# Two of the three early loads of the output projection's weights move behind the last four value units

## The chip, the cores and the metric

The kernel runs on one core of a Trainium2 chip. The metric is the device time of one execution in microseconds (us), the median of several runs. A profiled execution gives, beside its time, a trace of every instruction on the engines: TensorE (PE, with its weight loads PEld), VectorE (DVE), ScalarE (ACT), GpSimd (POOL) and SyncE (SP), which here issues the transfers, and of the 16 DMA engines that carry them out.

## What is computed

One inference step of a decoder trunk of two layers, on 512 new prompt tokens and 8 x 4 sample tokens (544 in all), with 1024 channels:

```
x += 0.5 * SwiGLU(RMSNorm(x))
z = RMSNorm(x) @ w_in          # split among convolution, pooling and sparse attention with an indexer
x += concat(y_conv, y_pool, y_attn) @ w_o
x += 0.5 * SwiGLU(RMSNorm(x))
```

For the samples the attention reads keys and values out of paged caches of 1024 positions (`cache_k`, `cache_v`, eight pages of 128 positions for each of eight sequences). A query keeps at most 256 keys, by the indexer's scores; here this is done with a mask over all keys. All data is 32-bit float.

## The kernel before

**Products.** A weight tile of 128 x 1024 floats (512 KB) is loaded into one of three buffers `raw`, by unit number modulo 3 (`load`, L405, on SP's queue). ACT copies it to the rounded type as `w_hi` (`hi`, L571), POOL subtracts to get `w_lo` (`lo`, L882), and TensorE makes three products for every tile (L1418). A load waits until the unit three before it has been split. The unit numbers of the output projection's eight tiles are 28 to 35.

**The sample attention's stage.** It runs in steps s = 0 to 26, an order that every engine follows in its own written-out loop. A key unit (steps 0 to 15) and a value unit (steps 11 to 26; v = s - 11) are each four cache pages of 256 KB. SP issues them one by one at L472, after a `value_load` of the page's number from SBUF (L469) where it wasn't kept from the keys. On TensorE `values(v)` (L1773) waits for all four pages of its unit, in the order v = 0 to 15. Pages of `v` 12 to 15 take buffers that value units 8, 7, 10 and 9 have left (`VSLOT`), so their issue waits for those units' products.

**Prompt attention in the same steps.** "Ticks" t = 0 to 17 are spread over the steps by `TICK_AT`: step 19 has t = 14, 21 has 15, 22 has 16 and 24 has 17; 20, 23, 25 and 26 have none. In a step with a tick, TensorE transposes the probabilities of group t - 2 (L1804), then, after `values`, makes that group's output (`prompt_values`, L1815). `prompt_values(m)` waits for both transposes to be emptied from PSUM: the even one by ACT (L796, `PTm_0`), the odd one by DVE (L1273).

**ACT's order in the last steps** is what the loop writes down:

- step 21: the output of group 12 (L803), `PT13_0`, exponentials (L826), then `hi_o(28)`
- step 22: group 13's output, `PT14_0`, exponentials
- step 23: `hi_o(29)` and nothing else
- step 24: group 14's output, then `PT15_0`
- behind the loop: group 15's output, the rounded copies of the attention channels (L849, L851), then `hi_o(30)` to `hi_o(35)`

**TensorE's order behind the loop:** the first half of the first projection tile (24 matmuls, needs unit 28 split), the samples' own outputs (L1785), the first half of the second tile (needs unit 29 split), then the rest.

**SP's order around the change:** pages of value units 5 to 11, the wait for `PN1` (a transpose at step 18), the loads 28, 29 and 30, pages of value units 12 to 15, the loads 31 to 35, the weights of the second feed-forward.

Of the kernel before, what the change touches and what calls it, by code (L numbers as in the profile page):

```python
# [31 lines left out]
P = 128  # L32
# [153 lines left out]
def trunk(nc, a):  # L186

    ctx = ExitStack()
    with ctx:
# [172 lines left out]
        def hold(eng, who, s, v):  # L362

            eng.wait_ge(s, v)
            eng.sem_inc(passed[who], 1)
# [3 lines left out]
        def unit0(l, ph):  # L369
            return l * U_LAYER + (0, U_FFN, U_FFN + U_MIX)[ph]  # L370

        def tile0(l, ph):
            return l * T_LAYER + T_START + (0, T_FFN, T_FFN + T_MIX)[ph]
# [4 lines left out]
        def T(l, name):  # L378

            return tile0(l, 1) + MIX_NO[name] + 1  # L380
# [20 lines left out]
        def _(sp):  # L401
            def load(l, ph, i, c, dst, src):

                hold(sp, "sp", units_split, unit0(l, ph) + 6 * i + c + 1)
                sp.dma_start(dst, src).then_inc(loaded[c % 3], 16)  # L405

            def k_rows(c):
                return raw[:, c % 3, :].rearrange("p (k n) -> p k n", k=KC)
# [6 lines left out]
            def ffn(l, f):  # L415
                ph = 2 * f
                gate, up = (a[f'ffn{f + 1}_{n}'].rearrange("l (k p) f -> l p k f", p=P) for n in ('gate', 'up'))
                down = a[f'ffn{f + 1}_down']

                def gate_up(i, j, c0):  # L420
                    for n, w in enumerate((gate, gate, up, up)):
                        load(l, ph, j, c0 + n, k_rows(c0 + n), w[l, :, :, ds(i * 256 + P * (n % 2), P)])

                def down_rows(i, j, c0):
                    for m in range(2):
                        load(l, ph, j, c0 + m, raw[:, (c0 + m) % 3, :], down[l, ds(i * 256 + m * P, P), :])

                gate_up(0, 0, 0)
                if f == 0:

                    with sp.Fori(0, DB) as j:
                        gate_up(j + 1, j, 4)
                        hold(sp, "sp", tiles, tile0(l, 0) + 1)
                        index_pages(l, j, range(0, NPG // 2))
                        if l == 0:
                            hold(sp, "sp", tp_done, 3)
                            sp.dma_start(a['scratch'][:, ds(16 * j, 16), :], tp_sb[:, :].unsqueeze(1).to_broadcast([NH, 16, NTP])).then_inc(s_scr, 16)
                        down_rows(j, j, 8)
                        index_pages(l, j, range(NPG // 2, NPG))
                with sp.Fori(0 if f else DB, FB - 1) as j:  # L440
                    gate_up(j + 1, j, 4)
                    down_rows(j, j, 8)
                down_rows(FB - 1, 0, U_FFN - 2)
# [12 lines left out]
            w_o = a['w_o'].rearrange("l (k p) f -> l p k f", p=P)  # L456
# [6 lines left out]
            def pages(l, u, dst, src, s, keep=False):  # L463

                for q in range(4):
                    at_ = (4 * (u // NPG) + q) * NPG + u % NPG
                    page = page_no.pop(at_, None)
                    if page is None:
                        page = sp.value_load(pt_sb[0:1, at_:at_ + 1], min_val=0, max_val=last_page)  # L469
                    if keep:  # L470
                        page_no[at_] = page
                    sp.dma_start(dst[:, q, :], src[l, page, :, :]).then_inc(s, 16)  # L472

            for l in range(DEPTH):
                ffn(l, 0)

                if l == 0:
                    sp.dma_start(a['pool_sample'].rearrange("l b t c -> (l b) t c")[:, 0:11, :],
                                 a['state_pool'].rearrange("l b t c -> (l b) t c")[:, DT:15, :]).then_inc(out_small, 16)
                hold(sp, "sp", tiles, tile0(l, 0) + 1)  # L480
                sp.dma_start(srow[0:DB * 15, 0, :], a['state_pool'].rearrange("l b t c -> l (b t) c")[l, :, :]).then_inc(st_loaded, 16)
                sp.dma_start(srow[0:DB * 2, 1, :], a['state_conv'].rearrange("l b t c -> l (b t) c")[l, :, :]).then_inc(st_loaded, 16)
                for g in range(4):
                    r = 64 * (g % 2)
                    sp.dma_start(pw[r:r + 64, g // 2, r:r + 64], a['pool_w'][l, g, :, :]).then_inc(pw_loaded, 16)


                for c in range(4):
                    k0, s = 4 * (c % 2), raw[:, c % 3, 0:512].rearrange("p (k n) -> p k n", k=4)
                    if c < 2:  # L490
                        load(l, 1, 0, c, s[:, :, 0:ID], w_in[l, :, k0:k0 + 4, C_KI:C_KI + ID])
                        sp.dma_start(s[:, :, ID:2 * ID], w_in[l, :, k0:k0 + 4, C_KI:C_KI + ID]).then_inc(loaded[c % 3], 16)
                    else:
                        load(l, 1, 0, c, s, w_in[l, :, k0:k0 + 4, D_IN - P:D_IN])

                def z_unit(n):
                    f0 = first_col[Z_TILES[n][:-1]] + P * int(Z_TILES[n][-1])
                    load(l, 1, 0, n + 2, k_rows(n + 2), w_in[l, :, :, f0:f0 + P])

                for n in range(2, 6):  # L500
                    z_unit(n)
                for n in range(6, 26):
                    z_unit(n)
                    if n == 24:
                        hold(sp, "sp", topk, l * TOPK_STEPS + 157)
                        for e in range(2):
                            sp.dma_start(best[32 * e:32 * e + 32, 1, :], best[32 - 32 * e:64 - 32 * e, 0, :]).then_inc(swapped, 16)

                def keys(u):

                    hold(sp, "sp", tiles, T(l, f'K{u - 4}_3' if u >= 4 else ('U1', 'V1', 'V3', 'V3')[u]))
                    pages(l, u, kp[KSLOT[u]], ck, k_loaded[KSLOT[u]], keep=u in KEPT)

                for u in range(4):
                    keys(u)
                hold(sp, "sp", s_scr, 16 * DB)

                src = bass.AP(a['scratch'].tensor, P - 1, [[NTP - 1, P], [P * NTP, NH], [1, 2 * P]])
                sp.dma_start(strip[:, :, :], src).then_inc(strip_loaded, 16)

                hold(sp, "sp", kin_done, l * 2 + 2)
                sp.dma_start(a['kidx_prompt'].rearrange("l b (t p) d -> l p (b t) d", p=P)[l, :, :, :], ki_st[:, 0:4, :]).then_inc(out_small, 16)
                sp.dma_start(a['kidx_sample'].rearrange("l b t d -> l (b t) d")[l, :, :], ki_st[0:NEWROWS, 4, :]).then_inc(out_small, 16)
                def vals(v):

                    if v == 0:
                        hold(sp, "sp", out_nat[0], (l + 1) * 96)
                        hold(sp, "sp", out_nat[1], (l + 1) * 64)
                    prev = [w for w in range(v) if VSLOT[w] == VSLOT[v]]
                    if prev:  # L530
                        hold(sp, "sp", sout_mm, l * 16 + prev[-1] + 1)
                    elif VSLOT[v] >= 2:
                        hold(sp, "sp", tiles, T(l, f'K{LAST_KEYS_IN[VSLOT[v]]}_3'))
                    pages(l, v, vp[VSLOT[v]], cv, v_loaded[VSLOT[v]])

                for u in range(4, 16):
                    keys(u)
                    if u >= VFIRST:
                        vals(u - VFIRST)
                for v in range(5, 16):  # L540
                    vals(v)
                    if v == 11:
                        hold(sp, "sp", tiles, T(l, 'PN1'))
                        for n in range(3):
                            load(l, 1, 0, 28 + n, k_rows(28 + n), w_o[l, :, :, n * P:(n + 1) * P])

                for n in range(3, 8):
                    load(l, 1, 0, 28 + n, k_rows(28 + n), w_o[l, :, :, n * P:(n + 1) * P])
                ffn(l, 1)

# [1368 lines left out]
```

## Time and profile before

| | us |
|---|---|
| median of three runs | 2400.13 (2398.59 to 2406.91) |
| span of the profiled execution | 2394.0 |
| TensorE busy with matmuls | 2316.4, 97% of the span |
| ACT, POOL, DVE busy | 745.0, 951.1, 1041.3 |
| DMA over the span | 261.38 MB, mean 109 GB/s |

The span is one execution as the profiler saw it; what lies around it makes up the 6.1 us to the median. The chain that ended last is followed backwards from the last instruction, each time to what released it: an engine's name with a share there is time that set the end. The windows view gives, for a stretch, the busy us of each engine, the granted TensorE clock (1.00 is 2.4 GHz, 0.50 is 1.2 GHz), the busy share of the DMA engines and GB/s. The time to landing of a transfer counts from the start of its issue on SP.

### The profile page before, as it was taken

What the parts mean: (1) busy time and instruction counts of PE and PEld (TensorE: products, weight loads), DVE (VectorE), ACT (ScalarE), POOL (GpSimd) and SP (SyncE); (2) the same over time, 40 slices, a digit from 0 to 9 for tenths busy, and PEclk for the clock granted to TensorE, in tenths of its full rate; (3) what the DMA queues carried; (4) which work ended last, traced back from release to release, by engine and by line L of the source; (5) the groups of instructions that cost most, each with busy time, mean ns of one, the idle gap of its engine ahead of it and who ended that gap; (6) DMA issues with size and microseconds to landing.
All of it is one profiled execution on the core that took longest, in us unless ns stands there. A gap on an engine that the chain in (4) does not pass through costs nothing.

```text
span 2394.0 us, 49628 instructions
## 1 busy us (share of the span) xinstructions
PE 2316.4 (97%) x19159; PEld 2209.4 (92%) x19159; DVE 1041.3 (43%) x1894; ACT 745.0 (31%) x1113; POOL 951.1 (40%) x507
## 2 busy tenths in 40 slices
PE   7999999999998999999999999999999899999998
PEld 7999999889765999999999999988996589999998
DVE  5323324589363432332442332354965614332334
ACT  4222222532453422222242122135225525222223
POOL 3443433356503343343443443433762034344342
PEclk9999999999999999999999999999999999999999
DMA  4433423223677132232322333322328842233231
GB/s 133 122 91 99 106 85 94 59 65 91 211 261 237 54 102 75 89 98 71 111 79 86 105 94 86 96 65 63 82 84 284 269 154 78 73 96 89 77 96 55
DMA packets 333242, 261.38 MB, mean 109 GB/s; under 512 B 35126, under 2 KB 286768, under 8 KB 333104
## 3 DMA queue, kind: packets, MB, share of 16 engines
q1 hardware_dynamic: 330814, 254.60, 36.1%
q0 software_dynamic: 1920, 4.59, 0.5%
q8 instruction: 81, 1.33, 0.2%
q10 hardware_dynamic: 386, 0.52, 0.1%
q14 instruction: 41, 0.34, 0.0%
HBM read 250.86 MB, written 8.85 MB: 108 GB/s over the span
## 4 chain that ended last, share of the span: by engine, by line
PE 91%; SPq 3%; ACT 2%; DVE 1%; DMA 1%; issue 1%; POOL 0%; DVEq 0%; POOLq 0%; ACTq 0%
PE ps L1418 83%; PE ps L1714 2%; SPq L472 1%; PE ps L1815 1%; PE ps L1734 1%; PE ps L1804 1%; SPq L469 1%; PE ps L1796 1%; DMA kp<-in_cache_k 1%; DMA vp<-in_cache_v 1%; PE ps L1578 1%; PE ps L1773 0%; SPq L405 0%; PE ps L1591 0%; DVE rms L1052 0%
## 5 line engine op out<-in xcount | busy, mean ns | idle before, releaser
L882 POOL TENSOR_TENSOR w_lo<-raw,w_hi 128x1024 fp32r<-128x1024 f32 (+1 forms) x336 | 811.1, 2427 | 1313.4 <-ACT w_hi L571 1308.6
L1418 PE MATMUL ps<-h_hi,w_hi 128*128 128x272 f32 x3904 | 803.1, 290 | 23.6 <-POOL w_lo L882 9.4
L1418 PE MATMUL ps<-h_lo,w_hi 128*128 128x272 f32 x3904 | 799.0, 289 | 0.8 <-DVE cat L1317 0.8
L1418 PE MATMUL ps<-h_hi,w_lo 128*128 128x272 f32 x3776 | 784.1, 289 | 0.0
L1418 PEld LDWEIGHTS ps<-h_hi,w_hi 128*128 128x128 f32 x3904 | 612.6, 189 | 32.1 <-issue 25.4
L1418 PEld LDWEIGHTS ps<-h_lo,w_hi 128*128 128x128 f32 x3904 | 613.4, 190 | 2.6 <-issue 2.6
L1418 PEld LDWEIGHTS ps<-h_hi,w_lo 128*128 128x128 f32 x3776 | 592.5, 190 | 0.0
L571 ACT ACTIVATE w_hi<-raw 128x1024 fp32r<-128x1024 f32 (+1 forms) x336 | 340.3, 1038 | 267.4 <-DMA raw<-in_ffn_gate 178.5
L1107 DVE SCALAR_TENSOR_TENSOR xT<-ps,xT 128x544 f32<-128x544 f32 x352 | 250.8, 722 | 175.2 <-PE ps L1418 174.0
L621 ACT ACTIVATE silu<-silu 128x544 f32<-128x544 f32 x88 | 58.0, 660 | 759.0 <-DVE silu L1095 759.0
L1418 PE MATMUL ps<-act_hi,w_lo 128*128 128x272 f32 x1408 | 291.4, 288 | 0.0
L1418 PE MATMUL ps<-act_hi,w_hi 128*128 128x272 f32 x1408 | 291.1, 288 | 0.0
L1418 PE MATMUL ps<-act_lo,w_hi 128*128 128x272 f32 x1408 | 290.2, 288 | 0.0
L1095 DVE TENSOR_TENSOR silu<-ps,rms 128x544 f32<-128x544 f32 x88 | 63.4, 724 | 414.1 <-PE ps L1418 414.0
L1086 DVE TENSOR_TENSOR gated<-ps,rms 128x544 f32<-128x544 f32 x88 | 63.8, 725 | 396.5 <-PE ps L1418 396.5
L1418 PEld LDWEIGHTS ps<-act_hi,w_hi 128*128 128x128 f32 x1408 | 221.4, 188 | 0.0
L1418 PEld LDWEIGHTS ps<-act_lo,w_hi 128*128 128x128 f32 x1408 | 221.3, 189 | 0.0
L1418 PEld LDWEIGHTS ps<-act_hi,w_lo 128*128 128x128 f32 x1408 | 219.7, 189 | 0.0
L626 ACT ACTIVATE act_hi<-gated 128x544 fp32r<-128x544 f32 x88 | 57.3, 651 | 136.5 <-DVE gated L1089 136.5
L1089 DVE TENSOR_TENSOR gated<-gated,silu 128x544 f32<-128x544 f32 x88 | 77.7, 883 | 9.2
L796 ACT ACTIVATE keysT<-ps 128x512 f32<-128x512 f32 x96 | 55.0, 596 | 78.8 <-PE ps L1714 78.8
L1714 PE MATMUL ps<-cst,kp 128*128 128x128 f32 x512 | 66.6, 280 | 6.6 <-DMA kp<-in_cache_k 5.9
(240 smaller groups left out, 1576.3 us busy)
## 6 DMA issues: line engine op xcount, KB each, us to landing
raw<-in_ffn_gate SPq DMA_DIRECT2D x88, 512.0 KB, 3.8
raw<-in_ffn_up SPq DMA_DIRECT2D x88, 512.0 KB, 3.8
raw<-in_ffn_down SPq DMA_DIRECT2D x88, 512.0 KB, 3.6
kp<-in_cache_k SPq DMA_DIRECT2D x128, 256.0 KB, 3.3
vp<-in_cache_v SPq DMA_DIRECT2D x128, 256.0 KB, 4.8
raw<-in_w_in SPq DMA_DIRECT2D x48, 512.0 KB, 3.7
raw<-in_w_o SPq DMA_DIRECT2D x16, 512.0 KB, 7.4
kipages<-in_cache_kidx SPq DMA_DIRECT2D x128, 32.0 KB, 1.8
```

The source lines that it names most:

```text
L469: page = sp.value_load(pt_sb[0:1, at_:at_ + 1], min_val=0, max_val=last_page)
L571: act.activation(w_hi[:, c % 6, 0:n], raw[:, c % 3, 0:n], ACT.Copy).then_inc(units_hi, 1)
L621: act.activation(silu[:, m, :], silu[:, m, :], ACT.Silu).then_inc(silu_done, 1)
L626: act.activation(act_hi[:, buf, m, :], gated[:, m, :], ACT.Copy).then_inc(acthi_done, 1)
L796: act.activation(dst, ps[:, RING_BANKS[RING_NO[name] % NRB], 0:n], ACT.Copy).then_inc(ring_act, 1)
L882: pool.tensor_tensor(w_lo[:, c % 6, 0:n], raw[:, c % 3, 0:n], w_hi[:, c % 6, 0:n].bitcast(F32), ALU.subtract).then_inc(units_split, 1)
L1086: dve.tensor_tensor(halves(gated[:, m, :]), pair(2 + m), halves(rms[:, :]), ALU.mult).then_inc(up_done, 1)
L1089: dve.tensor_tensor(gated[:, m, :], gated[:, m, :], silu[:, m, :], ALU.mult).then_inc(gu_done, 1)
L1095: dve.tensor_tensor(halves(silu[:, m, :]), pair(m), halves(rms[:, :]), ALU.mult).then_inc(gr_done, 1)
L1107: dve.scalar_tensor_tensor(halves(xT[:, c, :]), pair(c % 4), 0.5, halves(xT[:, c, :]), ALU.mult, ALU.add).then_inc(x_updates, 1)
L1418: ins = pe.matmul(out[:, hf, :], w, x[:, HT * hf:HT * (hf + 1)], start=first and w is w0 and x is xh, stop=last and w is w1)
L1714: ins = pe.transpose(ps[:, bank, P * c:P * (c + 1)], kp[slot][:, q, P * c:P * (c + 1)], ident)
```

## The change

In each layer only unit 28 is still loaded between value units 11 and 12. Units 29 and 30 are loaded behind value unit 15, in the loop that loads 31 to 35. Nothing else is changed: not ACT's order, nor any wait of another engine.

```diff
                     if v == 11:
                         hold(sp, "sp", tiles, T(l, 'PN1'))
-                        for n in range(3):
-                            load(l, 1, 0, 28 + n, k_rows(28 + n), w_o[l, :, :, n * P:(n + 1) * P])
-
-                for n in range(3, 8):
+                        load(l, 1, 0, 28, k_rows(28), w_o[l, :, :, 0:P])
+
+                for n in range(1, 8):
                     load(l, 1, 0, 28 + n, k_rows(28 + n), w_o[l, :, :, n * P:(n + 1) * P])
                 ffn(l, 1)
```

## Rows read from the trace of the kernel before

**Rows 1.** The page: busy us of each engine, and the chain by engine.

```profile
PE 2316.4 (97%) x19159; PEld 2209.4 (92%) x19159; DVE 1041.3 (43%) x1894; ACT 745.0 (31%) x1113; POOL 951.1 (40%) x507
...
PE 91%; SPq 3%; ACT 2%; DVE 1%; DMA 1%; issue 1%; POOL 0%; DVEq 0%; POOLq 0%; ACTq 0%
```

**Rows 2.** Chain that ended last, layer 0: start us, us, what.

```profile
728.27 0.78 SPq L405
...
729.16 3.57 SPq L405
...
742.03 6.96 DMA vp<-in_cache_v
...
749.12 1.07 PE ps L1773 x8
...
751.17 3.20 PE ps L1418 x24
```

**Rows 3.** The same chain in layer 1.

```profile
1918.34 7.11 DMA vp<-in_cache_v
...
1925.59 1.07 PE ps L1773 x8
...
1927.64 4.74 PE ps L1418 x24
```

**Rows 4.** DMA issues from 727.77, 729.16, 735.43, 742.52: count, size, us to landing.

```profile
raw<-in_w_o SPq DMA_DIRECT2D x1, 512.0 KB, 6.9
...
raw<-in_w_o SPq DMA_DIRECT2D x1, 512.0 KB, 8.9
...
vp<-in_cache_v SPq DMA_DIRECT2D x1, 256.0 KB, 5.3
...
raw<-in_w_o SPq DMA_DIRECT2D x1, 512.0 KB, 8.3
```

**Rows 5.** DMA traffic from 732.80 to 734.45, nearly all of it 512-byte packets.

```profile
DMA packets 1022, 0.52 MB, mean 312 GB/s; under 512 B 16, under 2 KB 1022, under 8 KB 1022
```

**Rows 6.** Windows, layer 0: busy of PE, PEld, DVE, ACT, POOL, clock, DMA share, GB/s.

```profile
740.00:743.40 3.40, 2.50 (x10) 0.52 (x10) 0.71 (x1) 0.07 (x1) 0.63 (x1) 0.50 1.06 390
...
746.80:750.20 3.40, 1.89 (x20) 0.28 (x16) 2.50 (x4) 1.97 (x4) 0.00 (x0) 1.00 1.15 318
```

**Rows 7.** Timeline of TensorE, layer 0: start, us, line; idle before and its releaser.

```profile
728.77 1.06 PE L1773 MATMUL ps<-vp,pTs 128*32 128x512 f32 x8 [0.22 <-DVE pTp L1273]
...
736.94 0.33 PE L1815 MATMUL ps<-pTp,vn 128*64 128x128 f32 x2
...
740.90 1.93 PE L1773 MATMUL ps<-vp,pTs 128*32 128x512 f32 x8 [3.52 <-DMA vp<-in_cache_v]
...
743.61 1.94 PE L1773 MATMUL ps<-vp,pTs 128*32 128x512 f32 x8 [0.16 <-DMA vp<-in_cache_v]
...
745.47 0.70 PE L1815 MATMUL ps<-pTp,vn 128*64 128x128 f32 x4
```

**Rows 8.** Timeline of ScalarE, layer 0, from step 21 into the projection.

```profile
734.73 1.06 ACT L571 ACTIVATE w_hi<-raw 128x1024 fp32r<-128x1024 f32 x1 [1.24 <-DMA raw<-in_w_o]
735.69 0.26 ACT L803 ACTIVATE cat<-ps 128x128 f32<-128x128 f32 x1
735.96 0.28 ACT L796 ACTIVATE pTp<-ps 128x128 f32<-128x128 f32 x1
...
736.90 1.04 ACT L571 ACTIVATE w_hi<-raw 128x1024 fp32r<-128x1024 f32 x1
...
746.58 2.19 ACT L849 ACTIVATE h_hi<-cat 128x512 fp32r<-128x512 f32 x4
...
755.69 2.94 ACT L571 ACTIVATE w_hi<-raw 128x1024 fp32r<-128x1024 f32 x3
```

**Rows 9.** Timeline of GpSimd and VectorE, layer 0.

```profile
735.97 4.66 POOL L882 TENSOR_TENSOR w_lo<-raw,w_hi 128x1024 fp32r<-128x1024 f32 x2 [100.95 <-ACT w_hi L571]
...
737.23 3.48 DVE L1343 TENSOR_SCALAR probs<-probs,stat 128x128 f32<-128x128 f32 x2
```

## The prediction

> **What bounds the kernel now.** I read the page first: TensorE is busy for 97% of the span and carries 91% of the chain that ended last [rows 1]. So a change counts only where TensorE is idle at the place that the change touches. The diff touches one place in each of the two layers, the end of the sample attention, and there the chain in order of time [rows 2, 3] is not on TensorE. In layer 0 it runs through SP's issues of weight and page loads, then through the last page of value unit 15 (issued 742.03, landed 748.98 after 6.96 us), and then returns to `values(15)` on TensorE at 749.12. The same in layer 1: the last page is issued at 1918.34 and lands at 1925.45, 7.11 us later. TensorE's timeline says how long that has lasted [rows 7]: it ends its work of step 22 at about 737.3, waits 3.52 us for the pages of unit 12, and then takes units 13, 14 and 15 in steps of 2.7 us (743.61 less 740.90) as their pages land.
>
> Is it SP's issuing or the transfers that are late there? Both show in the chain: two of the three weight loads cost SP 0.78 and 3.57 us of issue [rows 2]. But the last page waits 6.96 us after its issue, and the DMA engines' share is 1.06 from 740 to 743.4, at 390 GB/s [rows 6]. Four pages are 1.05 MB, and 1.05 MB at 390 GB/s is 2.7 us, the very pitch at which TensorE gets its units. The transfers set the end and SP runs ahead of them; its 3.57 us are its wait behind a full queue, and to save them saves nothing beyond what the queue holds less.
>
> **What the removal in front gives.** The landings in order: weight tile 28 at 727.77 + 6.9 = 734.7, tile 30 at 729.16 + 8.9 = 738.1, the last page of unit 12 at 735.43 + 5.3 = 740.7, the last page of unit 15 at 749.0, tile 31 at 742.52 + 8.3 = 750.8 [rows 2, 4]. The transfers thus land in the order of issue. Tiles 29 and 30 together take 738.1 - 734.7 = 3.4 us of it (1.05 MB at the 312 GB/s of their packets [rows 5] is also 3.4). With both gone from in front, each of units 12 to 15 lands 3.4 us earlier: 737.3, 740.0, 742.8 and 745.6. Issue allows it: unit 12's pages wait for `values(8)`, which ends at 729.8 [rows 7], 3 us before their present issue. At 737.3 TensorE is just free, so the wait of 3.52 us for unit 12 goes. If TensorE had to wait for nothing else, the change would give 3.4 us in each layer.
>
> The Trainium skill, "DMA: Bandwidth & Descriptors", in its table of figures, has 512 bytes as the smallest transfer at line rate. The trace disagrees mildly: 512-byte packets move at 312 GB/s [rows 5], the pages at 390 [rows 6]. By the page's rule the two tiles would be worth 1.05 MB at 390 GB/s, 2.7 us and not 3.4.
>
> **What the removal adds behind.** Tile 29 now lands behind unit 15. Tile 31 lies in that place today, 1.8 us behind the last page (750.8 less 749.0) [rows 2, 4], so tile 29 lands at 745.6 + 1.8 = 747.4, against about 736.5 now. For the projection itself this would be early enough, but the tile has a reader in the middle of the attention. ACT's `hi_o(29)` stands at step 23, ahead of the output of group 14 and of `PT15_0` of step 24. In the trace before it starts at 736.90 without a wait [rows 8]. After the change ACT stands there until 747.4, and behind it are queued `PT15_0`, group 15's output and the rounded copies of the attention channels. Who waits for that: TensorE's `prompt_values(15)`, which needs `PT15_0` emptied, and behind it, in TensorE's order, `values(14)` and `values(15)`. Their pages landing at 742.8 and 745.6 is of no use to them.
>
> The sum from there, layer 0:
> - tile 29 has landed at 747.4, and ACT starts `hi_o(29)` at 747.5;
> - L571, L803, L796 in this order took 734.73 to 736.24 at step 22, 1.5 us [rows 8]: `PT15_0` is done at 749.0;
> - `prompt_values(15)` starts at 749.1 and takes 0.4 (full clock; half as many matmuls take 0.33) to 0.7 (half clock) [rows 7]: 749.5 to 749.8;
> - `values(14)` takes 1.0 at full clock (1.07 in the row of `values(15)`) to 1.9 at half clock [rows 2, 7]: `values(15)` starts at 750.5 to 751.7.
>
> Before, it starts at 749.12. The layer loses 1.4 to 2.6 us; I take 2.3, since the first of these matmuls come after some 7.7 us of idle (741.3 to 749.1) and in the row before even 3.5 us of idle were followed by half clock [rows 6, 7]. Layer 1 has the same order and the same pitch, its tail issue to landing being 7.11 against 6.96 [rows 2, 3]: again 2.3. Sum +4.6 us, on a span of 2394.0: 2398.6, and with the 6.1 us between span and median 2404.7.
>
> **What costs nothing, and by what cover.** Tile 29's low part (POOL, 2.33 us each [rows 9]) is ready at 748.6 + 2.4 = 751.0; TensorE wants it after `values(15)`, the new rows, 24 matmuls (3.20 [rows 2]) and L1785, not before 756. The rounded copies (2.19 [rows 8]) start at about 750.1 and end at 752.3, wanted after 756 too. Tiles 30 to 32 are split only from 755.69 on today [rows 8]; tile 30 would land by about 749.3, tile 32, which now waits for the split of 29 at 751.0, by about 755, and ACT reaches it two copies (2 us) after the start at about 758. If that cover failed, each us would be a us of TensorE. POOL's two subtractions in a row hold the VectorE normalisation of group 15 for 3.48 us [rows 9]; with tile 29 gone from there it should end about 2.3 us earlier, at 738.5, ahead of unit 13's pages: no gain of its own. Nothing in the second feed-forward moves against TensorE.
>
> **The rivals.**
> 1. *The units arrive early and ACT is no hindrance* (faster). For it: the chain names only SP and DMA, and ACT's share is 2% [rows 1]. Against it: ACT's order is written out in the code and `prompt_values(15)` can't run without `PT15_0`. It needs tile 29 to be in by about 740, with 16 pages ahead of it. Then -3.4 in each layer: 2393.3. Chance 0.05.
> 2. *Tile 29 overtakes pages* (no change). The landings above are in order of issue, but only as far as a few rows show. If the tile landed together with unit 15's last page at 745.6, all of the sum would move by 1.8 us: +0.5 in each layer, 2401.1. Chance 0.17. The Trainium skill, "DMA: Bandwidth & Descriptors", on queues, rings and completion order, says just this: completion is not first in, first out per issuing engine, though each DMA engine takes its ring in order. The rows above show no overtaking.
> 3. *The clock stays low* (slower). The idle of TensorE grows from two pieces of under 4 us to one of 7.7. If the clock is at its lower level from 749.1 until the first tile's 24 matmuls are through, `prompt_values(15)`, `values(14)`, `values(15)` and the new rows cost 0.3 + 3 x 0.9 more and the 24 matmuls at most as much again as at full clock, 3.2 (layer 1 shows them at 4.74 for 3.20 [rows 2, 3]): 6.2 on top of the full-clock loss of 1.4, so 7.6 in layer 0 and 7.6 - 1.5 = 6.1 in layer 1, which has 1.5 of it already. Together 13.7: 2413.8. It decides against "no change" from about 6 us a layer. Against it: in layer 0 the lower clock of 740 to 746.8 was followed by full clock although TensorE worked only 1.89 of the next 3.40 us [rows 6]. Chance 0.13.
> 4. *The change does not do what it says*: the order on SP's queue is plain in the diff, and each load waits only for splits that are long done. Chance 0.01.
>
> **How the numbers follow.** Forecast as summed (+2.8 to +5.2 over both layers, so 2403 to 2405.3): 0.64. The likeliest time is 2404.7. The range: below, to the overtaking tile with the spread of three runs (1.5 us down, 2398.59 against 2400.13), 2398; above, towards the low clock, partly reached, 2411.5. That leaves out rival 1 and the upper half of rival 3. About 0.5% (12 us) is what a measurement of this kernel can tell from no change. Faster by more than that needs -6 in each layer, and even rival 1 gives 3.4: 0.02. Slower by more needs nearly all of rival 3: 0.08. Within it: 0.90.
>
> **What would show it right or wrong.** In the profile after: TensorE takes unit 12 at about 737.5 instead of 740.90 with nearly no wait, and unit 13 at about 740; ACT's `hi_o(29)` has a wait of some 9 us with the DMA of `w_o` as its releaser; the chain passes through that load, L571 and L796 instead of through the last page; `values(14)` and `values(15)` follow each other within 2 us with no wait for a page; `values(15)` starts about 2.3 us later than now. If the wait on ACT is there but short, tile 29 has overtaken. If the 24 matmuls take nearer 5 us than 3.2, the clock is the third rival's. I am wrong in kind if `values(15)` starts before 749.

## The result, and the profile after

The changed kernel takes 2404.55 us in the median (2400.13 to 2410.63), the kernel before in the same measurements 2401.24 (2398.04 to 2406.91). The ratio is 1.0015, with a 95% interval of 1.0008 to 1.0022: 3.3 us lost by the medians, a small loss, but one clear of noise. Measured once more beside the experiments it was 2404.4 against 2401.44, ratio 1.0019 (1.0008 to 1.0031). In every run on record the time is 1.8 to 2.0 us over the span; so the profiled execution before, with a span of 2394.0, took some 2396, faster than any of its 22 timed ones, and the 6.1 us to the median are mostly not what lies around the span. The profiled execution of the changed kernel is its slowest: 2410.63 us with a span of 2408.7, 14.7 us over the span before. That is more than the change costs, so below only stretches are compared, and never the two spans. One execution of the kernel with two early tiles (below) took 3762.75 us at a mean granted clock of 0.555, and is left out of all comparisons. The lines of the changed kernel stand one lower than before from the diff on (L1773 is L1772).

The chain that ended last, layer 0, issue gaps left out; it answers [rows 2]:

```profile
737.76 10.38 DMA raw<-in_w_o
...
748.22 0.07 ACT w_hi L570
...
749.18 0.26 ACT cat L802
749.44 0.18 ACT pTp L795
...
750.06 0.69 PE ps L1814 x4
750.75 3.57 PE ps L1772 x16
754.32 1.50 PE ps L1776 x8
```

The last page of the values is gone from the chain. In its place stands the load of tile 29, then the three ACT instructions of steps 23 and 24, then `prompt_values(15)`, then `values(14)` and `values(15)` as one block of 16 matmuls without a gap.

TensorE's timeline, layer 0, beside [rows 7]:

```profile
738.14 1.06 PE L1772 MATMUL ps<-vp,pTs 128*32 128x512 f32 x8 [0.49 <-DMA vp<-in_cache_v]
...
741.00 1.06 PE L1772 MATMUL ps<-vp,pTs 128*32 128x512 f32 x8 [1.00 <-DMA vp<-in_cache_v]
750.06 0.69 PE L1814 MATMUL ps<-pTp,vn 128*64 128x128 f32 x4 [7.99 <-ACT pTp L795]
750.68 3.64 PE L1772 MATMUL ps<-vp,pTs 128*32 128x512 f32 x16
754.25 1.57 PE L1776 MATMUL ps<-vn,pTn 32*32 32x512 f32 x8
```

Units 12 and 13 come more than 2 us earlier (counted from the mark below), as their pages land; then TensorE waits 7.99 us for ACT. ACT's own lines, beside [rows 8]:

```profile
735.38 1.06 ACT L570 ACTIVATE w_hi<-raw 128x1024 fp32r<-128x1024 f32 x1 [2.45 <-DMA raw<-in_w_o]
...
748.22 1.06 ACT L570 ACTIVATE w_hi<-raw 128x1024 fp32r<-128x1024 f32 x1 [10.69 <-DMA raw<-in_w_o]
749.18 0.26 ACT L802 ACTIVATE cat<-ps 128x128 f32<-128x128 f32 x1
749.34 0.27 ACT L795 ACTIVATE pTp<-ps 128x128 f32<-128x128 f32 x1
```

To compare stretches of different executions I count from a common mark, the samples' first outputs on TensorE (L1784 or L1785, step 20), to the start of the second projection tile. Behind it TensorE's next waits come some 47 us later and are the same in both profiles (1.75 and 0.7 us), so the change moves nothing there. In these profiles:

| kernel | layer 0 | layer 1 | median us | ratio to before (95%) |
|---|---|---|---|---|
| before | 24.5 | 26.6 | 2401.24 | 1 |
| changed | 29.7 | 27.3 | 2404.55 | 1.0015 (1.0008 to 1.0022) |
| changed, again | 30.5 | 27.8 | 2404.40 | 1.0019 (1.0008 to 1.0031) |

The stages are one execution each, the ratios many: the 6.0 us that the first profile shows over both layers are more than the 3.3 to 4.6 us of the timed runs. In "changed, again" the pages of units 12 and 13 were used 3.3 to 3.5 us earlier than before, in both layers.

### The profile page after: what moved, and what is told of

The parts are those of the page before. It is cut to its first block, busy times and chain, and to the rows that moved or that the text cites. A ratio compares the mean times of both kernels' runs of the same rounds, so it can differ in the third digit from the quotient of the medians.

```text
span 2408.7 us, 49628 instructions
## 1 busy us (share of the span) xinstructions
PE 2320.8 (96%) x19159; PEld 2212.7 (92%) x19159; DVE 1035.8 (43%) x1894; ACT 745.5 (31%) x1113; POOL 952.6 (40%) x507
## 4 chain that ended last, share of the span: by engine, by line
PE 92%; DMA 2%; DVE 2%; SPq 2%; ACT 1%; issue 1%; POOL 0%; DVEq 0%; POOLq 0%; ACTq 0%
PE ps L1417 83%; PE ps L1713 2%; PE ps L1814 1%; SPq L472 1%; PE ps L1772 1%; PE ps L1803 1%; PE ps L1733 1%; DMA kp<-in_cache_k 1%; DMA raw<-in_w_o 1%; PE ps L1795 1%; PE ps L1577 1%; SPq L469 0%; PE ps L1590 0%; PE ps L1693 0%; DVE rms L1051 0%
## 5 line engine op out<-in xcount | busy, mean ns | idle before, releaser
L1417 PE MATMUL ps<-h_hi,w_hi 128*128 128x272 f32 x3904 | 802.7, 290 | 23.7 <-POOL w_lo L881 9.0
```

The costliest lines, as they stand in the source:

```text
L1417: ins = pe.matmul(out[:, hf, :], w, x[:, HT * hf:HT * (hf + 1)], start=first and w is w0 and x is xh, stop=last and w is w1)
```

## The experiments

The theory: the transfers in front of the pages are worth some 3.4 us a layer, and the changed kernel gets them and loses them again, since ACT's `hi_o(29)` waits for tile 29 ahead of `PT15_0`. Its rival: nothing was to be had from the transfers, and the loss is something else (the clock after the longer idle, or a cost of the new order on the queue). Each kernel below was timed against the kernel before on its own chip; the ratio is the number to compare. All these differences are under half a percent; "clear of noise" means that the 95% interval of the ratio leaves out 1.

### Split of tile 29 out of the way of `PT15_0`

To the changed kernel:

```diff
-                    if s in (21, 23):
-                        hi_o(28 + s // 23)
+                    if s in (21, 24):
+                        hi_o(28 + s // 24)
```

> The changed kernel with one more edit: ACT's split of tile 29 stands at the end of step 24, behind group 14's output and PT15_0, in place of step 23. Theory A (the transfers in front are worth 3.4 us a layer, and the changed kernel loses them because ACT stands in front of PT15_0 until tile 29 has landed): values(14) and values(15) follow the landing of their pages, values(15) starts at about 745.7 in layer 0, and the time is 2 x 3.4 = 6.8 us under the kernel before, near 2394.5, that is 10 us under the changed kernel. Theory B (the transfers were no real gain, or the lower clock after the idle makes the loss): at or above the changed kernel's 2404.5, at the least not under the kernel before's 2401.

Measured: 2400.11 us, ratio 1.0000 (0.9988 to 1.0012). Some 4 us better than the changed kernel (the two intervals overlap at their ends), no better than the kernel before. Theory A's time was missed by 5.6 us, and by the time alone this is theory B's weaker form. The trace decides: it shows that the first half of theory A holds and where the gain is lost. TensorE, layer 0 (the mark is at 731.05):

```profile
745.84 1.07 PE L1772 MATMUL ps<-vp,pTs 128*32 128x512 f32 x8 [0.28 <-DMA vp<-in_cache_v]
...
754.52 1.86 PE L1784 MATMUL ps<-cst,o_own 128*128 128x16 f32 x8 [3.43 <-DVE o_own L1309]
```

`values(15)` starts 14.8 us behind the mark, against 18.0 before (749.12 less 731.13): 3.2 us won (1.7 in layer 1). But the second samples' outputs now wait 3.43 us for VectorE (1.73 in layer 1). ACT and VectorE say why:

```profile
747.56 1.06 ACT L570 ACTIVATE w_hi<-raw 128x1024 fp32r<-128x1024 f32 x1 [4.20 <-DMA raw<-in_w_o]
748.52 0.26 ACT L802 ACTIVATE cat<-ps 128x128 f32<-128x128 f32 x1
748.87 2.19 ACT L848 ACTIVATE h_hi<-cat 128x512 fp32r<-128x512 f32 x4
```

```profile
749.53 4.02 DVE L1346 TENSOR_TENSOR h_hi<-cat,h_hi 128x512 fp32r<-128x512 f32 x4 [5.93 <-ACT h_hi L848]
753.48 0.74 DVE L1309 SCALAR_TENSOR_TENSOR o_own<-ps,sstat,cst 128x512 f32<-128x512 f32 x1
```

The split still stands in front of the rounded copies, VectorE makes their low parts in front of `o_own`, and TensorE needs `o_own` ahead of the second tile. The wait has only moved to its next reader. The four low parts also take 4.02 us, against 2.50 in the changed kernel's own profile, where GpSimd's subtraction had ended at 751.80, just before them. Here GpSimd subtracts until 751.20, and nearly all of the difference is in the first low part: 2.21 us (749.53 to 751.74) for 0.69.

### The same edit with all three tiles early

> The kernel before with only that edit on ACT (split of tile 29 at step 24 behind PT15_0), all three tiles loaded early as before. Control for e1. Theory A: ACT did not wait for tile 29 there, so nothing changes: within 1.5 us of the kernel before. If the gain of e1 came from ACT's order by itself (rival C), this one is faster by the same 7 us.

Measured: 2399.08 us, ratio 0.9992 (0.9981 to 1.0003). No difference that can be told from none, as theory A has it: at the most 4.6 us, and not the 7 us of rival C. ACT's order alone is worth nothing that these runs can tell; its gain comes together with the later load.

### Only tile 30 moved behind

To the kernel before:

```diff
-                        for n in range(3):
+                        for n in range(2):
...
-                for n in range(3, 8):
+                for n in range(2, 8):
```

> The kernel before with only tile 30 moved behind value unit 15; tiles 28 and 29 stay early, ACT's order as it was. Theory A: one tile less in front of the pages is worth 1.5 to 1.7 us a layer and no reader is hurt (tile 30 is split only after the samples' own outputs): about 3.2 us under the kernel before, near 2398. Theory B (no gain from transfers): same as the kernel before.

Measured: 2397.13 us, ratio 0.9987 (0.9977 to 0.9996), that is 3.1 us by the ratio (1.0 to 5.5), for an expected 3.2. The stage is 23.6 and 25.3 us, 0.8 and 1.3 shorter than before. The transfers are worth something, and half of the change, the half without a reader in the attention, is a gain clear of noise, though its size is known only roughly.

### Tile 29 between value units 13 and 14

To the changed kernel:

```diff
                         load(l, 1, 0, 28, k_rows(28), w_o[l, :, :, 0:P])
+                    if v == 13:
+                        load(l, 1, 0, 29, k_rows(29), w_o[l, :, :, P:2 * P])
 
-                for n in range(1, 8):
+                for n in range(2, 8):
```

> The changed kernel with tile 29 loaded between value units 13 and 14 instead of behind 15; tile 30 behind 15; ACT's order unchanged. The bytes in front of the last page are those of e3. Theory A: tile 29 lands at about 741.8 in layer 0, ACT is through PT15_0 at about 743.4, before unit 14's pages at 744.5, so the last page sets the end again: like e3, about 3 us under the kernel before. If any wait of ACT at tile 29 costs by itself, it lies between e3 and the changed kernel (2399 to 2404).

Measured: 2400.93 us, ratio 0.9995 (0.9984 to 1.0006). A partial miss: it should have been like the kernel before it. TensorE, layer 0 (mark at 732.65):

```profile
741.36 1.06 PE L1774 MATMUL ps<-vp,pTs 128*32 128x512 f32 x8 [0.83 <-DMA vp<-in_cache_v]
745.18 0.69 PE L1816 MATMUL ps<-pTp,vn 128*64 128x128 f32 x4 [2.76 <-ACT pTp L797]
746.11 1.93 PE L1774 MATMUL ps<-vp,pTs 128*32 128x512 f32 x8 [0.23 <-DMA vp<-in_cache_v]
748.94 1.94 PE L1774 MATMUL ps<-vp,pTs 128*32 128x512 f32 x8 [0.90 <-DMA vp<-in_cache_v]
750.81 1.93 PE L1778 MATMUL ps<-vn,pTn 32*32 32x512 f32 x8
```

As expected the wait for ACT ends (745.2) before the pages of unit 14 are used, and the last page sets the end again: `values(15)` starts 16.3 us behind the mark, 1.7 us earlier than before. But it and the next matmuls take 1.93 us in place of 1.06: the clock is at its lower level, and the gain of 1.7 is gone before the projection starts. The stage is 27.0 us, 2.5 longer than before. In this profile the wait for ACT costs no time at its own place, and the time is lost behind it. That the clock is the whole of the difference to the kernel with two early tiles was not shown; the two intervals overlap.

### Split behind the rounded copies

To the changed kernel:

```diff
-                    if s in (21, 23):
-                        hi_o(28 + s // 23)
+                    if s == 21:
+                        hi_o(28)
...
                 for c in range(4, KC):
                     act.activation(cat_hi(c)[:, 0:SEQ], cat[:, c, 0:SEQ], ACT.Copy).then_inc(cathi_done, 1)
+                hi_o(29)
```

> The changed kernel with ACT's split of tile 29 moved further: behind the rounded copies of the attention channels, ahead of the samples' own columns. In e1 the pages' gain arrived (values(15) 14.8 us after the first samples' outputs on TensorE, against 18.0 before) and was lost again behind it: the split, waiting for tile 29, held the rounded copies, VectorE's low parts and behind them o_own, so that the second samples' outputs waited 3.4 us. Theory A2: with the split behind the copies nothing on the way waits for tile 29 until the second tile's products: 3.2 us a layer under the kernel before, near 2394.5, ratio about 0.997. Rival: tile 29's low part is then itself late for the second tile (tile landed at 747.5, split by 751 in layer 0, wanted at about 752); if so, TensorE waits at the second tile and the gain is 1 us a layer or less.

Measured: 2394.61 us, ratio 0.9972 (0.9959 to 0.9984); expected were 2394.5 and 0.997. This is, within the interval, the gain that the removal in front was worth by the sum, now that nothing stands behind tile 29 but its own use. `values(15)` starts 14.9 and 14.3 us behind the mark (before: 18.0 and 18.6). ACT, layer 0:

```profile
741.89 2.19 ACT L848 ACTIVATE h_hi<-cat 128x512 fp32r<-128x512 f32 x4
748.40 1.06 ACT L570 ACTIVATE w_hi<-raw 128x1024 fp32r<-128x1024 f32 x1 [4.33 <-DMA raw<-in_w_o]
```

The same 4 us of waiting for the tile are there, and nobody waits for ACT in them. The rival of this experiment, the second tile late for TensorE, did not show: its first matmul waits 0.41 us, for the samples' columns, as before.

### `o_own` ahead of the low parts

To the kernel of the first experiment, on VectorE:

```diff
+                s_own(1)
                 for c in range(4, KC):
                     cat_low(c, SEQ)
-                s_own(1)
```

> The e1 kernel (split of tile 29 at the end of step 24) with VectorE's o_own of the second half set ahead of its four low parts. Theory A2: the loss in e1 is VectorE's order behind ACT's wait; here o_own follows values(15) at once, and the low parts (4 us beside the subtraction on GpSimd, 2.5 alone) are wanted only after the first half of the second tile: gain as e6, near 2394.5 to 2396. If the time stays at e1's 2400, the loss is not at o_own.

Measured: 2396.17 us, ratio 0.9980 (0.9969 to 0.9991), 0.2 us above the expected 2394.5 to 2396. The other cure works too. VectorE and TensorE, layer 0:

```profile
748.60 0.75 DVE L1309 SCALAR_TENSOR_TENSOR o_own<-ps,sstat,cst 128x512 f32<-128x512 f32 x1 [10.39 <-PE ps L1776]
749.26 2.96 DVE L1346 TENSOR_TENSOR h_hi<-cat,h_hi 128x512 fp32r<-128x512 f32 x4
```

```profile
752.76 0.96 PE L1784 MATMUL ps<-cst,o_own 128*128 128x16 f32 x8
```

`o_own` follows the new rows at once, and the second samples' outputs start without a wait. So `o_own` was where the first experiment lost its gain. In layer 1 the second tile still waits 1.98 us for the samples' columns, where 0.41 is usual.

### The idle filled

To the changed kernel:

```diff
                         values(s - VFIRST)
+                    if t == 17:
+                        for _ in range(7):
+                            pe.matmul(ps[:, 3, :], ident, kT[:, 0, 0:512], start=True, stop=True)
```

> The changed kernel with seven extra fp32 matmuls of 128x512 into an unused PSUM bank per layer, between values(13) and prompt_values(15), where TensorE waits 8 us for ACT; they are worked off before ACT is through. They compute nothing that is used. If the lower clock after that wait is part of the changed kernel's loss (its profile shows values(14), values(15) and the new rows at 5.1 us against 3.0 at full clock), this one is 2 to 4 us faster than the changed kernel, near or under the kernel before. If the clock is no part of it: equal to the changed kernel, 2404.5, or slower by what the matmuls overrun.

Measured: 2401.09 us, ratio 0.9997 (0.9984 to 1.0010). By the ratios that is 4.3 us better than the changed kernel (1.0015), though the two intervals overlap at their ends. TensorE, layer 0 (each of the seven matmuls shows as two):

```profile
741.91 6.28 PE L1838 MATMUL ps<-kT,cst 128*128 128x512 f32 x14
749.92 0.44 PE L1814 MATMUL ps<-pTp,vn 128*64 128x128 f32 x4 [1.74 <-ACT pTp L795]
750.29 1.92 PE L1772 MATMUL ps<-vp,pTs 128*32 128x512 f32 x16
752.15 1.06 PE L1776 MATMUL ps<-vn,pTn 32*32 32x512 f32 x8
```

The 16 matmuls take 1.92 us in place of 3.64, the new rows 1.06 in place of 1.57, in a layer whose ACT waits just as long for tile 29 (10.44 us for 10.69). In layer 1 the tile landed early, and the useless matmuls overran: `PT15_0` was emptied at 1930.16, and `prompt_values(15)` started only behind the last of them at 1932.74, some 2 us late. So this kernel pays something for its filling. The windows of the changed kernel and of this one (columns as in [rows 6]):

```profile
746.00:750.00 4.00, 0.00 (x0) 0.00 (x0) 0.00 (x0) 1.39 (x3) 0.55 (x1) 0.50 1.14 278
750.00:754.00 4.00, 3.94 (x20) 0.92 (x20) 2.18 (x4) 2.47 (x5) 1.80 (x1) 0.50 0.25 70
```

```profile
746.00:750.00 4.00, 2.26 (x8) 0.74 (x8) 0.00 (x0) 1.39 (x3) 0.68 (x1) 1.00 0.94 239
750.00:754.00 4.00, 4.00 (x35) 1.55 (x36) 2.57 (x5) 2.47 (x5) 1.69 (x1) 1.00 0.24 60
```

The granted clock is 0.50 (1.2 GHz) after the idle and 1.00 (2.4 GHz) where TensorE was kept at work. The stages of this profile are 26.7 and 25.9 us, 2.9 and 1.4 shorter than the changed kernel's, in keeping with the 4.3 us of the ratios. So of the changed kernel's loss a good part is the clock that comes with the wait.

### Both together, and the filling alone

The same useless matmuls into the kernel with the split behind the copies (two ahead of `values(14)`, one ahead of `values(15)`), and into the kernel before (three ahead of 12, one each ahead of 13, 14 and 15).

> The kernel of e6 (split of tile 29 behind the rounded copies) with two extra matmuls of 128x512 into an unused PSUM bank ahead of values(14) and one ahead of values(15), in TensorE's waits for their pages. In e6's profile values(15), the new rows and the first matmuls of the projection still ran at the lower clock (from values(15) to the second tile 10.2 and 9.4 us, where 6.5 is full clock). If the clock theory holds: up to 3 us a layer faster than e6, near 2390. If the lower clock is not kept off by so little work: equal to e6, 2394.6; if the extra matmuls are in the way: slower than e6 by up to 2.7 us a layer.

> The kernel before with extra matmuls of the same kind in its waits for pages: three ahead of values(12), one each ahead of 13, 14 and 15; order of loads and ACT as before. Control for e10 and for the share of the clock in the kernel before. Its pages land as before, so only what ran at the lower clock behind values(15) can be won (1.5 us in layer 1 of its profile, none in layer 0): 0 to 2 us faster than the kernel before.

Measured: 2392.76 us, ratio 0.9968 (0.9956 to 0.9979), and 2400.21 us, ratio 1.0001 (0.9990 to 1.0012). Filling the kernel before gains nothing that can be told. Filled, the kernel with the split behind the copies has the fastest ratio of all, but it is not told from the unfilled one (0.9972). In the profiles they are 7.4 us apart, and so the two were run again on one chip:

> The kernel of e6 once more, beside that of e10 on the same chip. In the profiles e10's stage (first samples' outputs to the second projection tile) is 20.6 and 20.8 us against e6's 25.1 and 23.7, 7.3 us over both layers, while the medians, taken on different chips, lie only 1.9 us apart. If e6's profile was a typical execution: e10 7 us under e6. If the lower clock falls on this place only in some executions: 1 to 3 us, and e6's stage in this profile differs from the first by more than 1 us in a layer.

> The kernel of e10 once more, as the partner of e6_again: stage again near 20.7 us in both layers (no lower clock in it, so nothing to vary), and a median 1 to 3 us under e6's by the second reading, 7 us by the first.

Measured: 2396.05 us, ratio 0.9982 (0.9972 to 0.9992), and 2394.20 us, ratio 0.9970 (0.9959 to 0.9981), 1.9 us apart once more, as the second reading has it. Its other half missed: the filled kernel's stage was not 20.7 us again but 25.1 and 21.9. In layer 0 it had the lower clock at unit 13 this time:

```profile
742.79 1.72 PE L1773 MATMUL ps<-vp,pTs 128*32 128x512 f32 x8 [2.13 <-DMA vp<-in_cache_v]
744.43 0.69 PE L1815 MATMUL ps<-pTp,vn 128*64 128x128 f32 x4
745.06 2.67 PE L1836 MATMUL ps<-kT,cst 128*128 128x512 f32 x4
747.66 1.06 PE L1773 MATMUL ps<-vp,pTs 128*32 128x512 f32 x8
```

The clock is the smaller part of it. Unit 13 starts 11.7 us behind the mark, 3.0 later than in the first profile, because its pages landed later; the clock was at full level until then. Behind it the useless matmuls (L1836) take 2.67 us for 1.98, and `values(14)` follows them without a wait: here they stand in the way themselves.

So both the landing of the pages and the place of the lower clock differ from one execution to the next, by several us of the stage, also for one and the same kernel (the unfilled one: 25.1 and 23.7, then 23.3 and 19.9). The second experiment's kernel, which is not told from the kernel before by its time, had 28.1 and 26.6 us in its profile. One profile can't tell such kernels apart; only the timed runs can.

The kernel with the split behind the copies beats both kernels, clear of noise: 0.9972 and 0.9982 in two measurements, some 4 to 7 us under the kernel before.

## Why the prediction was right

**What bounds the place.** Right. In the profile after, units 12 and 13 of layer 0 start 7.6 and 10.4 us behind the mark, against 9.8 and 12.5 before: 2.2 and 2.1 us earlier, less than the forecast 3.4. In layer 1 they are 4.4 and 4.8 us earlier, in the second profile 3.3 to 3.5 in both layers, so that 3.4 is right in the mean of the eight. With the reader out of the way (four profiles, without extra matmuls) `values(15)` moved by 1.2 to 5.1 us, 3.3 in the mean, and moving one tile gave 3.1 us over both layers for 3.2. That the 3.57 us of SP's issue are no term of their own was not tested by a run of its own, but the profile after bears it out. The last page of layer 0 was issued 4.2 us earlier than before (6.7 us behind the mark for 10.9) and landed only 2.0 us earlier (15.8 for 17.9): it took 9.1 us to land instead of 6.96.

**ACT's wait.** Right in place and size. `hi_o(29)` was to start at 747.5, 16.4 us behind the mark. It started 17.7 and 15.5 us behind it in the two layers of the first profile and 16.7 in both of the second. From there to the start of `prompt_values(15)` 1.6 us were forecast, and it took 1.84 (748.22 to 750.06). The wait on TensorE was 7.99 us for 7.7; ACT's own was 10.69, for the "some 9" among the signs.

**The sum.** +4.6 us forecast, +3.3 by the medians, +3.6 and +4.6 by the two ratios. (That the 6.1 us between span and median were misread does not touch the forecast: it is the median before plus 4.6.) The forecast has two parts: 1.4 us a layer of lateness at full clock, 2.8 in all, and 0.9 a layer for the lower clock, 1.8 in all. The second was sized by choice rather than by a row, and it was too small. I let half of `prompt_values(15)` and `values(14)` run at half clock and all the rest at full. In both layers of the first profile, `prompt_values(15)`, both value units and part of the new rows run at the lower level; value units and new rows take 5.1 us for 3.0 in layer 0. Put at full clock, the stages of the two profiles of the changed kernel are 2.7 and 2.9 us longer over both layers than those of the kernel before, put at full clock too (1.5 us of its layer 1). That is the 2.8 of the sum. The lower clock takes the rest, 3.2 and 4.3 us in these two profiles for the 1.8 forecast.

The timed runs give less in all than these two profiles, and they don't settle how the loss divides. With the idle filled the changed kernel is not told from the kernel before (-0.7 us by the ratio, -3.8 to +2.4), which would leave little for the lateness, while its profile, at full clock, is still 3.2 us longer over both layers than that of the kernel before, some 2 of them from the filling's overrun in layer 1. So the time came out near the forecast although the term of the clock was too small; how much of that is luck can't be said from these runs.

**The rivals.** The faster one (ACT no hindrance) is excluded by the chain. The overtaking tile too: tile 29 landed at 748.14, the last page at 746.4 (issued 737.27, 9.1 us to landing), so the order of issue held, 1.7 us apart for a forecast 1.8. The third rival, the lower clock, is true in kind and not in extent: the 24 matmuls of the first tile took 3.22 us, full clock, in layer 0, and 3.20 in layer 1 of the first profile; only in layer 0 of the second did the lower clock reach into them (some 4.6 us). The range's lower end, 2398, is not what the prediction's words give: 2401.1 less 1.5 is 2399.6.

**The covers.** All held in the changed kernel. One was thinner than I made it. I had put the rounded copies down as wanted only after 756, with `o_own` left out: VectorE makes their low parts ahead of it, so they are wanted at the end of `values(15)`. In the changed kernel `o_own` still ran on time, since everything was late together. In the first experiment, where the pages' earlier landing counted, it was this that took the gain. The normalisation of group 15 ended 8.7 us behind the mark and not 7.4, still ahead of unit 13.

## What to carry to other kernels

A load that is moved behind others must be followed to its first reader in program order, and from there to all that the reader's engine has queued behind the wait: here the data was early enough for its use and too late for its place. When a wait is taken out of such a queue, look for the next reader along the same engine before counting the gain; here it took two steps to get 2 to 3 us a layer out of a change that lost some 2. And a wait of TensorE can cost more than its length, where the matmuls behind it run at the lower clock (here 3.64 us for 1.92), by an amount that varies between executions.

## What the runs showed of the hardware

- The lower clock came and went within one stage: in the changed kernel TensorE was idle from 742.1 to 750.06, and the granted clock was 0.50 from 746 to 754 and 1.00 again from 756, while with 6.28 us of matmuls in that gap it stayed at 1.00. Filling was no guarantee: in the second profile of the kernel with both edits it was lower at unit 13 all the same, after a wait of 2.13 us.
- The loads of SP's queue landed in order of issue in the rows of before and in the profile after, and a page issued into it 4.2 us earlier landed 2.0 us earlier.
- VectorE beside GpSimd: VectorE's four low parts took 2.50 us alone, and 4.02 us where GpSimd was still subtracting at their start. VectorE's two scalings of group 15 took 3.48 us beside two subtractions of GpSimd [rows 9], and 1.48 us in the changed kernel, beside the end of one; those of group 14 took 0.48 us with GpSimd idle:

```profile
734.07 0.48 DVE L1342 TENSOR_SCALAR probs<-probs,stat 128x128 f32<-128x128 f32 x2
...
737.76 1.48 DVE L1342 TENSOR_SCALAR probs<-probs,stat 128x128 f32<-128x128 f32 x2
```
